# Sums of squares over the heads of q and k: two f32r products of split squares in place of one fp32 product

### What is the reference?

```python
def rms_norm(x, g):
    xf = x.astype(jnp.float32)
    y = xf * lax.rsqrt(jnp.mean(xf * xf, axis=-1, keepdims=True) + EPS)
    return y.astype(x.dtype) * g
...
def attn_heads(part, n_heads, g):
    return rms_norm(part.reshape(*part.shape[:-1], n_heads, HEAD_DIM), g)
...
        p_lat = jnp.split(n_lat @ w_in[l], IN_SPLITS, axis=-1)
        p_ctx = jnp.split(n_ctx @ w_in[l], IN_SPLITS, axis=-1)

        k_ctx = attn_heads(p_ctx[1], ATTN_KV_HEADS, g_k[l])
...
        q_lat = apply_rope(attn_heads(p_lat[0], ATTN_HEADS, g_q[l]), cos, sin)
        k_lat = apply_rope(attn_heads(p_lat[1], ATTN_KV_HEADS, g_k[l]), cos, sin)
```

### Which lines change?

The operand of the sum is split in two. ScalarE squares the tile twice, once into the fp32 tile `qk_r` as before and once into an f32r tile (`squares_hi`); VectorE subtracts the second from the first and stores the rest in f32r (`squares_lo`). The block matrix of ones is copied once into f32r (`blk_r`). TensorE multiplies it with the high part and with the rest, and adds both in one PSUM bank. The new tiles lie in columns of `nh0` that belong to the context tokens; there is one pair of them, so that a second Square into it waits for the products before it (`k_ss`). Two semaphores from earlier stages are used again. The subtraction stands in VectorE's list in slot QK_SLOTS[x].

```diff
--- before.py
+++ after.py
@@ -1600,6 +1600,16 @@
 
     srcs = [at(f"src{n}", 120 + 2 * n, [512]) for n in range(4)]
     qk_r = [at("qk_r0", 128, [512]), at("qk_r1", 130, [512])]
+    blk_r = nh0[:, 2, SEQ:SEQ + P]
+
+    def squares_hi(w):
+        return nh0[:, 0:2, SEQ:TOK] if w == 512 else nh0[:, 0, SEQ:TOK]
+
+    def squares_lo(w):
+        return nh0[:, 3:5, SEQ:TOK] if w == 512 else nh0[:, 3, SEQ:TOK]
+
+    def by_rows(a, w):
+        return a.rearrange("p (a b) -> p a b", a=2) if w == 512 else a
     sines = [at("sines0", 132, [512]), at("sines1", 134, [512])]
     rope_t = [at("rope_t0", 136, [2, 512]), at("rope_t1", 168, [2, 512])]
     qs = at("qs", 0, [HEADS, SEQ], F32R)
@@ -2299,6 +2309,8 @@
     v_units = [x for x, (kind, _, _) in enumerate(QK_UNITS) if kind == "v"]
 
     qk_copies = [{"k": 4, "q": 2, "v": 0}[kind] for kind, _, _ in QK_UNITS]
+    sq_high, SQ_HIGH0 = silu_c_done, 5
+    sq_split, SQ_SPLIT0 = rstd_copied, 6
     k_sq, k_ss, k_ln, k_exp, k_norm, k_perm, k_a, k_b, k_rot, k_hi, k_lo = (
         sem(n) for n in ("k_sq", "k_ss", "k_ln", "k_exp", "k_norm", "k_perm", "k_a", "k_b", "k_rot", "k_hi", "k_lo"))
     v_turned, v_hi, v_lo = sem("v_turned"), sem("v_hi"), sem("v_lo")
@@ -2336,6 +2348,11 @@
                 if m >= 2:
                     act.wait_ge(k_norm, m - 1)
                 nc.scalar.activation(r, src, ACT.Square).then_inc(k_sq, 1)
+                if m == 0:
+                    act.wait_ge(g_oz, N_GROUPS)
+                else:
+                    act.wait_ge(k_ss, m)
+                nc.scalar.activation(squares_hi(w), by_rows(src, w), ACT.Square).then_inc(sq_high, 1)
             if h == QK_SLOTS[x] + 1:
                 act.wait_ge(k_ss, m + 1)
                 nc.scalar.activation(r, ps[SS_BANKS[m % 2]][:, 0:w], ACT.Ln, bias=eps, scale=1.0 / HD)\
@@ -2376,13 +2393,14 @@
                 continue
             m = normed_units.index(x)
             if h == QK_SLOTS[x] + 1:
-                pe.wait_ge(k_sq, m + 1)
+                pe.wait_ge(sq_split, SQ_SPLIT0 + m + 2)
                 if m >= 2:
                     pe.wait_ge(k_ln, m - 1)
                 else:
                     pe.wait_ge(g_pred, 2 * N_ITEMS)
-                pe.matmul(ps[SS_BANKS[m % 2]][:, 0:w], cst[:, K_BLK, :], qk_r[m % 2][:, 0:w], start=True, stop=True)\
-                    .then_inc(k_ss, 1)
+                o = ps[SS_BANKS[m % 2]][:, 0:w]
+                pe.matmul(by_rows(o, w), blk_r, squares_hi(w), start=True, stop=False)
+                pe.matmul(by_rows(o, w), blk_r, squares_lo(w), start=False, stop=True).then_inc(k_ss, 1)
             if h == QK_SLOTS[x] + 3 and x in rotated_units:
                 n = rotated_units.index(x)
                 pe.wait_ge(k_norm, m + 1)
@@ -2410,6 +2428,17 @@
                                             ALU.subtract).then_inc(v_lo, 1)
                 continue
             m = normed_units.index(x)
+            if h == QK_SLOTS[x]:
+                if m == 0:
+                    dve.wait_ge(g_oz, N_GROUPS)
+                    dve.wait_ge(mask_loaded, 32)
+                    nc.vector.tensor_copy(blk_r, cst[:, K_BLK, :]).then_inc(sq_split, 1)
+                else:
+                    dve.wait_ge(k_ss, m)
+                dve.wait_ge(k_sq, m + 1)
+                dve.wait_ge(sq_high, SQ_HIGH0 + m + 1)
+                nc.vector.tensor_tensor(squares_lo(w), by_rows(qk_r[m % 2][:, 0:w], w), squares_hi(w).bitcast(F32),
+                                        ALU.subtract).then_inc(sq_split, 1)
             if h == QK_SLOTS[x] + 7:
                 dve.wait_ge(k_hi, sum(qk_copies[:x + 1]))
                 for half in range(2):
```

### What did one profiled run look like?

How to read it: one execution, slowest core, us unless ns; L and a number is a source line. 1 busy time by engine, 2 the same in 40 slices (tenths; PEclk the granted TensorE clock), 3 DMA queues, 4 the chain that set the end, 5 groups by cost and what they waited for, 6 DMA issues and landing times.

```text
span 2637.0 us, 36708 instructions
## 1 busy us (share of the span) xinstructions
PE 2583.7 (98%) x14324; PEld 2155.4 (82%) x14324; DVE 1556.7 (59%) x2464; ACT 764.9 (29%) x1299; POOL 613.2 (23%) x596
## 2 busy tenths in 40 slices
PE   7999999999999999999999999999999999999998
PEld 6888888888888877877777789988778888888887
DVE  5644554344534447248674488968458666666665
ACT  4100000000000025243436578862033232222224
POOL 0165456565440000004440037550000000000001
PEclk9999999999999999999999999999999999999999
DMA  7222212222211103122233210014401211111122
GB/s 279 72 68 68 65 56 81 92 90 83 88 65 41 41 19 128 46 73 61 65 92 120 88 45 1 1 55 154 128 17 49 64 54 51 54 48 48 48 64 88
DMA packets 198293, 187.73 MB, mean 71 GB/s; under 512 B 7645, under 2 KB 149770, under 8 KB 198026
## 3 DMA queue, kind: packets, MB, share of 16 engines
q1 hardware_dynamic: 190160, 171.83, 20.5%
q10 hardware_dynamic: 7994, 13.97, 1.4%
HBM read 161.39 MB, written 24.38 MB: 70 GB/s over the span
## 4 chain that ended last, share of the span: by engine, by line
PE 91%; DVE 4%; ACT 2%; issue 1%; DMA 1%; ACTq 0%; POOL 0%; SPq 0%; DVEq 0%; POOLq 0%
PE psum L234 21%; PE psum L235 21%; PE psum L236 21%; PE psum L1170 5%; PE psum L1172 5%; PE psum L1173 5%; PE psum L2538 3%; PE psum L2558 1%; PE psum L2557 1%; PE psum L2507 1%; PE psum L2508 1%; PE psum L2136 1%; PE psum L342 0%; PE psum L585 0%; DVE wl L199 0%
## 5 line engine op out<-in xcount | busy, mean ns | idle before, releaser
L234 PE MATMUL psum<-nh,wh 128*128 128x512 f32 (+1 forms) x1664 | 619.0, 372 | 4.1 <-DVE nl L636 2.7
L235 PE MATMUL psum<-nl,wh 128*128 128x512 f32 (+1 forms) x1664 | 605.3, 364 | 0.0
L236 PE MATMUL psum<-nh,wl 128*128 128x512 f32 (+1 forms) x1664 | 604.8, 363 | 0.0
L234 PEld LDWEIGHTS psum<-nh,wh 128*128 128x128 f32 x1664 | 314.7, 189 | 61.9 <-issue 7.0
L235 PEld LDWEIGHTS psum<-nl,wh 128*128 128x128 f32 x1664 | 314.7, 189 | 50.7 <-issue 4.1
L236 PEld LDWEIGHTS psum<-nh,wl 128*128 128x128 f32 x1664 | 314.3, 189 | 50.3
L234 PE MATMUL psum<-hidh,wh 128*128 128x512 f32 (+1 forms) x880 | 328.7, 373 | 2.3 <-DVE h L974 2.3
L235 PE MATMUL psum<-hidl,wh 128*128 128x512 f32 (+1 forms) x880 | 324.7, 369 | 0.0
L236 PE MATMUL psum<-hidh,wl 128*128 128x512 f32 (+1 forms) x880 | 323.9, 368 | 0.0
L197 DVE CAST wh<-raw 128x1024 fp32r<-128x1024 f32 x112 | 86.1, 768 | 320.5 <-PE psum L236 320.4
L941 ACT ACTIVATE silu_a<-psum 128x512 f32<-128x512 f32 (+1 forms) x66 | 34.7, 527 | 826.5 <-PE psum L236 826.5
(11 more groups left out here) (365 smaller groups left out, 4755.4 us busy)
## 6 DMA issues: line engine op xcount, KB each, us to landing
raw<-in_w_ffn_up_dram SPq DMA_DIRECT2D x88, 512.0 KB, 3.9
mod_part<-in_w_mod_dram SPq DMA_DIRECT2D x96, 256.0 KB, 4.2
raw<-in_w_ffn_down_dram SPq DMA_DIRECT2D x44, 512.0 KB, 3.5
raw<-in_w_in_dram SPq DMA_DIRECT2D x34, 512.0 KB, 3.9
mod_raw<-in_w_mod_dram SPq DMA_DIRECT2D x12, 1024.0 KB, 11.0
gates_saved<-staged ACTq DMA_DIRECT2D x40, 256.0 KB, 2.0
merge_gate<-gates_saved SPq DMA_DIRECT2D x8, 1024.0 KB, 5.1
x_rows<-in_x_dram SPq DMA_DIRECT2D x8, 512.0 KB, 8.3
```

Source lines behind the costliest of these rows:

```text
L234: pe.matmul(o, hi_w, hi_x, start=first, stop=False)
L235: pe.matmul(o, hi_w, lo_x, start=False, stop=False)
L236: return pe.matmul(o, lo_w, hi_x, start=False, stop=last)
```

### How fast was the old version?

| | before |
|---|---|
| time, median of 3 | 2636.41 us |
| the profiled execution's own time | 2639.05 us |
| its span | 2637.0 us |
| granted TensorE clock, mean | 0.997 of full speed |
| PE busy | 2583.7 us (98%) |
| DVE busy | 1556.7 us (59%) |
| ACT busy | 764.9 us (29%) |
| POOL busy | 613.2 us (23%) |
| chain that ended last | PE 91%, DVE 4%, ACT 2%, issue 1%, DMA 1% |

### What did the forecast say?

The prediction took TensorE, its queue in order, to bound this stage, with ScalarE's list nearly full beside the k units. It summed 3 + 2 + 1.5 - 4.2 to about +2.5 us and predicted 2639 us, range 2633.5 to 2645.

### Did it help?

The kernel now needs 0.61% more time.

The changed kernel takes 2655.68 us (median of 4 runs, 2651.01 to 2658.09), beside 2636.53 us before (4 runs); the ratio is 1.0061, 95% interval 1.0047 to 1.0075. By that interval it is slower by 12 to 20 us, and the time lies outside the predicted range. (Ratio and interval are as recorded; the quotient of the two medians is 1.0073.)

A forecast was written before the change was run, and what follows sets the result against it.

The forecast's parts named there:

- The removed pass: On TensorE, two f32r products replace one two-pass fp32 product: 0.40 us freed per full unit, about 4.2 us in all.
- The sum waits for its operand: TensorE's sum of squares gets its operand 1.4 us later: some 3 us in the k units, 2 us in q units.
- ScalarE's longer list: In the k units, the second Square of 0.63 us per unit adds up to about 2.3 us over four units.
- The swap waits for the scaling: VectorE's list, held up by the subtraction, delays the scaling and so the swap of the halves: 1 to 2 us.
- The strongest way to the other side: Whole kernel: slack absorbs nearly all the added work, the removed passes count in full, and it takes 2633 us.

### Why was the prediction wrong?

The prediction was 2639 us (2633.5 to 2645), next to no change; the kernel took 2655.68 us, a ratio of 1.0061 to the kernel before. The main cause is that for every second unit VectorE's new subtraction stands in its list ahead of the scaling of the unit before. VectorE waited 47.6 us in front of it for ScalarE's second Square, the scaling came late, and TensorE waited 9.5 us for it ahead of the product that swaps the halves; behind the longest waits TensorE's clock was at half. With the subtraction moved one slot down the list, and every instruction kept, the ratio fell from 1.0061 to 1.0012. In what follows "the stage" is the time from the first Square to the first product of the attention scores, 115.4 us before and 131.0 after.

Point by point:

- *The removed pass: right for one product, too much in total.* It was put at 0.40 us for a full unit, 4.2 in all. Where no operand is late, the stretch of TensorE's list around the sum shrank from 1.32 to 0.90 us, by 0.42. But where the pair waits for its operand, if only for a moment, and the one product had not, some 0.3 us of that is lost again: with the order mended on both sides, all the pairs together saved 2.8 us. With one f32r product and nothing in exchange the stage became 5.5 us shorter, of 6.7 us of removed work.
- *The sum waits for its operand: right in size, its reason half right.* Five us of new waits were forecast (3 over the first four units, which it calls the k units, and 2 in the q units behind them); they grew from 2.6 to 6.9 us, by 4.3, of which 3.5 in the first four units and 0.8 behind them. The prediction charged 2.3 us to ScalarE's longer list. A second Square that nothing waits for, put into the kernel before, cost nothing that shows (ratio 0.9997); with the sum waiting for it, and no subtraction, the waits grew by 1.8 us. So the price is that of a later operand: of the chain Square, Square, subtraction behind other entries of the lists. Both Squares one slot earlier and the subtraction one later left 1.8 us of waits of the sum.
- *The swap waits for the scaling: the step that failed.* The prediction saw that the subtraction would hold up VectorE's list, and gave it 1 to 2 us. It was 9.5 us. The prediction gives no working for its 1 to 2 us, and the only length that it has for the subtraction is its work, 0.69 us for each unit; but what VectorE spends there is waiting time: it stands until ScalarE has come to the Square of the next unit, past an evacuation and the copies of an older unit. With the second Square put into the kernel before, a bare wait of VectorE for it made the stage 10.1 us longer, though it added no work. The trace before the change had the warning in it: on ScalarE an Exp ended at 1424.10 us and the Square of the next unit started at 1427.72, behind an evacuation and four copies. The scaling needs the Exp, the subtraction that Square. The Trainium skill (PSUM — Partial Sum Buffer, Engine vs sequencer instructions) says that the "ScalarE/VectorE/GpSimdE queues are strict FIFO"; the trace agrees, with 4.15 us in which VectorE stood idle in front of the subtraction, though the input of the scaling, a later entry of its list, was ready 0.09 us into them.

```profile
1423.68 0.42 ACT L2344 ACTIVATE qk_r<-qk_r 128x256 f32<-128x256 f32 x1
1424.10 0.60 ACT L1830 ACTIVATE staged<-psum 128x512 f32<-128x512 f32 x1
...
1425.10 2.59 ACT L2360 ACTIVATE kh<-src 64x512 fp32r<-64x512 f32 x4 [0.40 <-ACT staged L1830]
1427.72 0.63 ACT L2338 ACTIVATE qk_r<-src 128x512 f32<-128x512 f32 x1
```

- *The clock: missing from the sum.* The granted clock was 1.00 in this stage before, and nothing was set down for it. In the changed kernel it fell to 0.50 at three waits of 2.95 to 4.54 us. With those waits filled by 44 products of no use, TensorE's waits and filling together made 16.3 us (16.4 and 16.0 of waits in the two traces without the filling), the clock stayed at 1.00, and the stage took 125.9 us and not 131.0 to 131.6. So 5.1 to 5.7 us of the loss is the clock, shown by that pair and not by the clock's records alone.

The sum with the measured terms: 4.3 (sum) + 9.5 (swap) + 5.1 (clock) - 4.2 (passes) = 14.7 us, beside a stage that grew by 15.6 us (115.4 to 131.0); with 2.8 us for the passes, as the pair with the mended order has it, the sum is 16.1. (The prediction's own sum, 3 + 2 + 1.5 - 4.2, is 2.3 and not 2.5; that changes nothing.) The terms are not independent, since the clock fell because of the waits; that is why moving the subtraction alone, which left waits of 8.3 us but no lowered clock, won back 12 us of the stage (131.0 to 118.8).

The strongest way to the other side that the prediction named, that slack absorbs the added work and the passes count in full (2633 us), was tried as well, by mending the order of both engines. The kernel then took 2637.34 us beside 2640.97, a ratio of 0.9985; but the kernel before, with its own Square moved in the same way, came to 0.9987. What was gained is the order, not the split.

### What carries over to other kernels?

On an engine that works through its list in order, price a new instruction by when its last input comes and by what stands behind it, not by its own duration: put it behind everything that is ready earlier. Compare a change with a kernel before whose order has been mended in the same way, else the gain of the order is credited to the change. And where the bounding engine idles a few microseconds at a stretch, look at the granted clock behind the wait, as the wait may be only three quarters of the bill (13.8 us of new waits and 5.1 us of clock here).

### What did the runs show that I had not expected?

Adding 9.9 us of useless products to the engine that bounds the kernel, in places where it stood waiting, made it 8.5 us faster (2657.13 to 2648.63 us); 5.7 us of it lie in the stage, where the clock now stayed up. The length of a wait did not tell by itself whether the clock falls: it fell behind waits of 2.97 us in the changed kernel and of 2.23 us in the one without the subtraction, but stayed at 1.00 behind one of 2.96 us in the kernel with the subtraction moved. And ScalarE, busy for 22 of the 27 us from 1418 to 1445 us, took 11 more Squares of 0.6 us with no effect that shows on the time, as long as nothing waited for them.
